# Small products, diagonal builds and state rows moved in a pool, conv and attention trunk on one core

### What does this kernel compute?

```python
def pool_mix(u, n_hist, w, scale):           # windows 2, 4, 8, 16, one for each 256 channels
    cs = cumsum(u) with a leading zero row
    diffs = [(cs[hi] - cs[lo]) / cnt - u[n_hist:] for each group's window]
    return einsum('btgc,gcd->btgd', stack(diffs), w) * scale

def conv_module(h, hist, w_in, b_in, dw, dw_b, ln_g, ln_b, w_out, b_out):
    a = h @ w_in + b_in
    glu = a[..., :D_MODEL] * jax.nn.sigmoid(a[..., D_MODEL:])
    full = jnp.concatenate([hist, glu], axis=1)
    c = depthwise_conv(full, dw, width=31) + dw_b
    c = jax.nn.silu(layernorm(c, ln_g, ln_b))
    return c @ w_out + b_out, full[:, -CONV_HIST:]

xp = xp + mixer(rmsnorm(xp, norm_mix[i]))    # the same for the sample rows xs
xp = xp + swiglu(rmsnorm(xp, norm_ffn[i]), w_gate[i], w_up[i], w_down[i])
```

### Which lines change?

- Conv stage, TensorE: history batches 2 and 3 move from behind tile 1 to behind tile 2; the mean products of tiles 4, 5 and 2 (first half) go ahead of the wait for the sum tile; the squares of tiles 1 and 3 are added into those of 2 and 4 by GpSimd, so that six tiles of squares are multiplied and not eight; six products of 512 columns without a reader (`keep_warm`) follow; in the first output tile the products with `mix_hi` no longer wait for `mix_lo`.
- Conv stage, GpSimd: the four diagonals are built before additions 1, 6, 11 and 20 of its second tile, and no longer three before the first and one before addition 20.
- Pool stages, TensorE: part of the history products go between bands. In the first pool stage a `keep_warm` is put in and band 2 comes ahead of the second half of the history.
- First pool stage: VectorE computes the state rows at its end, and GpSimd stores them after its sums of squares.

```diff
+DIAGONALS_AT = (1, 6, 11, 20)
@@ pool, TensorE
                 bands(0)
-                bands(1)
                 if q == 0:
+                    bands(1)
                     start_vecs(5, 0, 1)
                     pe.wait_ge(hist_in, 16)
                     pe.wait_ge(bands_in, 16)
-                    history(0, 0, KT).then_inc(hist_done, 1)
+                    history(0, 0, 4)
+                    pe.wait_ge(tp_taken, 5)
+                    keep_warm(acc[:, 3, :], x_rows[:, 0, 0:512])
+                    bands(2)
+                    history(0, 4, KT).then_inc(hist_done, 1)
+                    samples()
+                    start_tile(6, 4, bank6, 6)
                 else:
-                    history(1, 4, KT).then_inc(hist_done, 1)
-                samples()
-                if q == 0:
-                    start_tile(6, 4, bank6, 6)
-                bands(2)
+                    history(1, 4, 6)
+                    bands(1)
+                    history(1, 6, KT).then_inc(hist_done, 1)
+                    samples()
+                    bands(2)
                 bands(3)
@@ conv, TensorE (ScalarE takes the batches in the same order)
-                    if i == 1:
+                    if i in (1, 2):
                         pe.wait_ge(hist_in, 48)
-                        for b in range(4):
+                        for b in range(2 * i - 2, 2 * i):
...
+                sources = [conv[:, 4, :], conv[:, 5, :], conv[:, 2, :], sq[:, 1, :], conv[:, 6, :]]
+                last_tile = conv[:, KT - 1, :]
+                pe.wait_ge(conv_pe_ready, 2)
+                mean_of(sources[0], 0)
+                mean_of(sources[1], 0)
+                pe.wait_ge(prod_added, (TAPS - 1) * len(POOL_TILES))
+                mean_of(sources[2], 0)
                 pe.wait_ge(conv_summed, 2)
-                mean_of(tile_sum, 0)
-                pe.wait_ge(prod_added, (TAPS - 1) * len(POOL_TILES))
+                mean_of(sources[3], 0)
                 pe.wait_ge(conv_pe_ready, 3)
-                for k in (4, 5, 2, 6):
-                    mean_of(conv[:, k, :], 0)
+                mean_of(sources[4], 0)
                 stacked(3, acc[:, 2, :])
...
-                for k in range(KT):
-                    pe.wait_ge(csq, k + 1)
+                for k in (0, 2, 4, 5, 6, 7):
+                    if k in (2, 4):
+                        pe.wait_ge(csq_added, k // 2)
+                    else:
+                        pe.wait_ge(csq, k + 1)
                     for h in range(2):
                         last = pe.matmul(pair[:, h, 0:HALF], avg[:], glu[:, k, h * HALF:(h + 1) * HALF],
                                          start=k == 0, stop=k == KT - 1)
                 last.then_inc(cvar, 1)
+                for _ in range(6):
+                    keep_warm(acc[:, 3, :], const[:, C_DIST:C_DIST + SEQ])
...
                             if i == 0:
+                                pe.wait_ge(mix_hi_ok, MIX["conv"] + t + 1)
+                                for w in (w_hi, w_lo):
+                                    for h in range(2):
+                                        pe.matmul(acc[:, h, 0:HALF], w[0][:, t * P:(t + 1) * P], mix_hi[:, t, h * HALF:(h + 1) * HALF],
+                                                  start=t == 0 and w is w_hi, stop=False)
                                 pe.wait_ge(mix_lo_ok, MIX["conv"] + t + 1)
-                            last = tile_products(At(m0 + i), t, At(u + i).slot(2), mix_hi[:, t, :], mix_lo[:, t, :], t == 0, t == KT - 1)
+                                for h in range(2):
+                                    last = pe.matmul(acc[:, h, 0:HALF], w_hi[0][:, t * P:(t + 1) * P],
+                                                     mix_lo[:, t, h * HALF:(h + 1) * HALF], start=False, stop=t == KT - 1)
+                            else:
+                                last = tile_products(...)
@@ pool, VectorE
-                dve.wait_ge(gains_in[q], 32)
-                if q == 0:
-                    dve.wait_ge(rows_in[4], 16)
-                else:
+                if q:
                     dve.wait_ge(tp_taken, TP["end"])
-                x_tok, xs_tok, _, _, out = POOL_IN[q]
-                for here, rows, col in (...): dve.scalar_tensor_tensor(...).then_inc(state_ready, 1)
+                    state_rows(1)
...
                 split(At(u + 3))
+                if q == 0:
+                    dve.wait_ge(rows_in[4], 16)
+                    state_rows(0)
@@ GpSimd
-                state_rows(q)
+                if q:
+                    state_rows(1)
                 add_squares(6 * q + 1)
+                if q == 0:
+                    state_rows(0)
...
-                    if t == 1:
-                        pool_e.wait_ge(taps_in, 256)
-                        for j in range(3):
-                            diagonals(j)
                     for w in range(1, TAPS):
                         p = (TAPS - 1) * t + w - 1
-                        if t == 1 and w == 20:
-                            pool_e.wait_ge(tile_stacked, 1)
-                            diagonals(3)
+                        if t == 1 and w in DIAGONALS_AT:
+                            j = DIAGONALS_AT.index(w)
+                            if j == 0:
+                                pool_e.wait_ge(taps_in, 256)
+                            if j == 3:
+                                pool_e.wait_ge(tile_stacked, 1)
+                            diagonals(j)
...
+                for k in (2, 4):
+                    pool_e.wait_ge(csq, k + 1)
+                    pool_e.tensor_tensor(glu[:, k, 0:T], glu[:, k - 1, 0:T], glu[:, k, 0:T], ALU.add).then_inc(csq_added, 1)
```

More of the change, by code:

```diff
@@ L387, in trunk_step @@
         taps_ready, taps_in, glu_in = sem("taps_ready"), sem("taps_in"), [sem(f"glu_in{n}") for n in range(2)]
-        conv_summed = sem("conv_summed")
+        conv_summed, csq_added = sem("conv_summed"), sem("csq_added")
         diag_ready, tile_stacked = sem("diag_ready"), sem("tile_stacked")
@@ L825, in mean_of @@
                     return pe.matmul(acc[:, h, 0:HALF], avg[:], src[:, h * HALF:(h + 1) * HALF],
-                                     start=src is tile_sum, stop=src is last_tile)
-                tile_sum, last_tile = sq[:, 1, :], conv[:, KT - 1, :]
+                                     start=src is sources[0], stop=src is last_tile)
+                sources = [conv[:, 4, :], conv[:, 5, :], conv[:, 2, :], sq[:, 1, :], conv[:, 6, :]]
[5 more added lines that the diff above has]
+                mean_of(sources[2], 0)
                 pe.wait_ge(conv_summed, 2)
-                mean_of(tile_sum, 0)
-                pe.wait_ge(prod_added, (TAPS - 1) * len(POOL_TILES))
+                mean_of(sources[3], 0)
                 pe.wait_ge(conv_pe_ready, 3)
-                for k in (4, 5, 2, 6):
-                    mean_of(conv[:, k, :], 0)
+                mean_of(sources[4], 0)
                 stacked(3, acc[:, 2, :])
                 pe.wait_ge(conv_summed, 4)
-                mean_of(tile_sum, 1)
-                for k in (4, 5, 2, 6):
-                    mean_of(conv[:, k, :], 1)
+                for src in sources:
+                    mean_of(src, 1)
                 pe.wait_ge(rstd_ready, 3)
@@ L853, in conv_mixer @@
                 pe.wait_ge(evacuated, m0)
+                assert u % 2 == 0 and m0 % 2 == 0
                 for k in range(KT + 2):
@@ L857, in conv_mixer @@
                             if i == 0:
-                                pe.wait_ge(mix_lo_ok, MIX["conv"] + t + 1)
-                            last = tile_products(At(m0 + i), t, At(u + i).slot(2), mix_hi[:, t, :], mix_lo[:, t, :], t == 0, t == KT - 1)
+                                pe.wait_ge(mix_hi_ok, MIX["conv"] + t + 1)
[3 more added lines that the diff above has]
+                                                  start=t == 0 and w is w_hi, stop=False)
+                                pe.wait_ge(mix_lo_ok, MIX["conv"] + t + 1)
+                                for h in range(2):
+                                    last = pe.matmul(acc[:, h, 0:HALF], w_hi[0][:, t * P:(t + 1) * P],
+                                                     mix_lo[:, t, h * HALF:(h + 1) * HALF], start=False, stop=t == KT - 1)
+                            else:
+                                last = tile_products(At(m0 + i), t, At(u + i).slot(2), mix_hi[:, t, :], mix_lo[:, t, :], t == 0, t == KT - 1)
                             if t == KT - 1:
@@ L1584, in update, with state_rows @@
                         split(At(u + 2))
+                def state_rows(q):
+                    dve.wait_ge(gains_in[q], 32)
+                    x_tok, xs_tok, _, _, out = POOL_IN[q]
+                    for here, rows, col in ((slice(96, P), x_tok[96:P, 3, :], 3), (slice(0, DEC), xs_tok[:], 4)):
+                        dve.scalar_tensor_tensor(out[here, :], rows, tok[here, RSTD + col:RSTD + col + 1], gain_rows[here, :],
```

(11 more changed lines are left out.)

### Where does the old version spend its time?

The page is one execution under the profiler, slowest core; times in us unless marked ns, Lnnn a source line. Parts: engine busy times, 40 slices in busy tenths (PEclk is TensorE's granted clock), DMA queues, the critical chain, the costliest instruction groups (busy, mean ns, idle before and its releaser), DMA issues.

```text
span 2155.2 us, 42235 instructions
## 1 busy us (share of the span) xinstructions
PE 2104.7 (98%) x17502; PEld 2040.9 (95%) x17502; DVE 1001.2 (46%) x1374; ACT 912.3 (42%) x1218; POOL 258.8 (12%) x251
## 2 busy tenths in 40 slices
PE   8999999999899999999999979999999999999999
PEld 7999999998499999999999859999999999999999
DVE  5444443367664444433466646444442264444322
ACT  5434432265454334322777744434432254343221
POOL 4000001059320000010111123000001120000000
PEclk9999999999999999999999999999999999999999
DMA  5332323244223333332532333333333313332332
GB/s 180 93 93 88 97 84 91 70 119 111 72 69 88 96 89 88 92 89 83 168 122 83 132 134 90 88 97 88 90 90 89 109 45 98 88 97 88 96 99 62
DMA packets 349435, 207.24 MB, mean 96 GB/s; under 512 B 9385, under 2 KB 340041, under 8 KB 349300
## 3 DMA queue, kind: packets, MB, share of 16 engines
q1 hardware_dynamic: 345476, 198.26, 31.1%
q0 software_dynamic: 3472, 6.96, 0.9%
q10 hardware_dynamic: 384, 0.55, 0.1%
HBM read 194.53 MB, written 8.60 MB: 94 GB/s over the span
## 4 chain that ended last, share of the span: by engine, by line
PE 92%; ACT 2%; DVE 2%; POOL 2%; issue 1%; DMA 0%; SPq 0%; ACTq 0%; POOLq 0%; DVEq 0%
PE acc L563 84%; POOL conv L2116 1%; PE pair L904 1%; PE pair L644 1%; PE bank L792 1%; PE bank L924 1%; PE pair L879 1%; DMA gain_rows<-in_norm_mix 0%; PE acc L959 0%; ACT w_hi L1135 0%; PE pair L1073 0%; PE bank L914 0%; ACT s_buf L1405 0%; PE acc L825 0%; PE acc L948 0%
## 5 line engine op out<-in xcount | busy, mean ns | idle before, releaser
L563 PE MATMUL acc<-xin_hi,w_hi 128*128 128x260 f32 x3456 | 985.6, 285 | 7.7 <-DVE w_lo L1548 6.6
L563 PE MATMUL acc<-xin_hi,w_lo 128*128 128x260 f32 x3456 | 979.8, 284 | 0.0
L563 PE MATMUL acc<-xin_lo,w_hi 128*128 128x260 f32 x3456 | 976.8, 283 | 0.0
L1135 ACT ACTIVATE w_hi<-raw 128x1024 fp32r<-128x1024 f32 (+1 forms) x332 | 345.0, 1039 | 987.7 <-PE acc L563 986.3
L563 PEld LDWEIGHTS acc<-xin_hi,w_hi 128*128 128x128 f32 x3456 | 653.8, 189 | 21.5 <-issue 13.8
L563 PEld LDWEIGHTS acc<-xin_hi,w_lo 128*128 128x128 f32 x3456 | 653.4, 189 | 0.0
L563 PEld LDWEIGHTS acc<-xin_lo,w_hi 128*128 128x128 f32 x3456 | 653.2, 189 | 0.2
L1548 DVE TENSOR_TENSOR w_lo<-raw,w_hi 128x1024 fp32r<-128x1024 f32 (+1 forms) x332 | 409.4, 1233 | 349.1 <-ACT w_hi L1135 349.1
L563 PE MATMUL acc<-h_hi,w_hi 128*128 128x260 f32 x1408 | 398.9, 283 | 0.0
L563 PE MATMUL acc<-h_lo,w_hi 128*128 128x260 f32 x1408 | 398.7, 283 | 0.0
L563 PE MATMUL acc<-h_hi,w_lo 128*128 128x260 f32 x1408 | 398.1, 283 | 0.0
(11 more groups left out here) (345 smaller groups left out, 1849.0 us busy)
## 6 DMA issues: line engine op xcount, KB each, us to landing
raw<-in_ffn_w_gate SPq DMA_DIRECT2D x88, 512.0 KB, 3.9
raw<-in_ffn_w_up SPq DMA_DIRECT2D x88, 512.0 KB, 3.9
raw<-in_ffn_w_down SPq DMA_DIRECT2D x64, 512.0 KB, 4.0
raw<-in_ffn_w_down SPq DMA_DIRECT2D x32, 384.0 KB, 3.5
raw<-in_attn_w_qkv SPq DMA_DIRECT2D x24, 512.0 KB, 4.0
raw<-in_conv_w_in SPq DMA_DIRECT2D x16, 512.0 KB, 4.0
raw<-in_conv_w_out SPq DMA_DIRECT2D x8, 512.0 KB, 4.2
in_mix<-in_cache_k SPq DMA_DIRECT2D x8, 512.0 KB, 5.2
```

Of the source, the lines that this page charges most:

```text
L563: last = pe.matmul(acc[:, b, 0:HALF], w[:, w_tile * P:(w_tile + 1) * P], v[:, h * HALF:(h + 1) * HALF], start=start and t == 0, stop=stop ...
L1135: act.activation(w_hi[n.slot(2)][:, 0:cols], raw[:, n.slot(4), 0:cols], ACT.Copy).then_inc(split_hi, 1)
```

### How long did it take before?

| | |
|---|---|
| median of 3 runs | 2155.46 us (2152.72 to 2158.25) |
| the profiled execution's own time, its span | 2157.05 us, 2155.2 us |
| granted TensorE clock over the span | 0.986 |
| busy: PE, DVE, ACT, POOL | 98%, 46%, 42%, 12% |
| chain that ended last, share by engine | PE 92%, ACT 2%, DVE 2%, POOL 2% |
| DMA | 207.24 MB, mean 96 GB/s |

### Faster or slower?

Change in run time: -0.43%.

| | before | after |
|---|---|---|
| median | 2154.36 us (6 runs, 2152.72 to 2158.65) | 2144.71 us (6 runs, 2140.05 to 2147.86) |
| ratio, 95% interval | | 0.9957 [0.9946, 0.9969] |
| profiled execution, its span | 2157.05, 2155.2 us | 2140.05, 2138.3 us |
| mean granted clock over the span | 0.986 (13 later runs: 0.987 to 0.990, mean 0.9884) | 0.992 to 0.996, mean 0.9937 |

What follows compares the result with a forecast made beforehand. TensorE, busy for 98% of the span, was taken as the bound, so gains could come only from its waits and half-clock stretches. The terms summed to 19.5 us, taken as 18 us: 2137.5 us, range 2128 to 2148.

Steps and rivals of the forecast that it cites:

- The direction: Whole kernel: faster, chance 0.93; within 0.3% had 0.05 and slower 0.02.
- the one on the conv loop: Conv loop: spreading GpSimd's diagonal builds and splitting the history batches shorten TensorE's waits and half clock, 10 us together.
- The spread builds: Conv loop: builds one at a time fit mostly into slack, sparing TensorE's w_lo wait and half clock; 6.5 of 8.3 us.
- took 1.5 us off for it: Conv loop: some gain given back where nearly full GpSimd and VectorE set the pace; sum 19.5 us taken as 18.
- The history batches: Conv loop: split over two tiles, they save part of a 2.5 us wait and 2.2 us of clock loss; 3.5 us.
- The end of the conv stage: End of conv stage: mean products moved ahead, fewer squares and warming products together gain 3 us.
- the mean products ahead: End of conv stage: mean products moved ahead of a wait gain about 1.5 us.
- The squares with GpSimd's two additions: End of conv stage: two of eight product pairs dropped, but waiting for two GpSimd additions ends squares about 0.8 us later.
- The warming products: End of conv stage: they fill the 6.4 us mix_lo wait, against about 5.8 us at half clock; 2.4 us gained.
- The first pool stage: First pool stage: without state rows ahead, the next band product starts sooner, against a slow stretch of about 9.5 us; 4.5 us.
- The second pool stage: Second pool stage: a stretch costing 3.4 us comes back if smaller clusters hold the clock; 2 us, with some doubt.

### Why was the prediction half right?

The forecast was 2137.5 us, 18 us under before, with a range of 2128 to 2148 us. Measured were 2144.71 us, 9.3 us less by the ratio (0.9957, interval 0.9946 to 0.9969). The direction was right; the failed step is the one on the conv loop, which counted 10 of the summed 19.5 us. The medians show nothing of it, and the traces 0.3 to 3.1 us: a wait of TensorE was priced at its full length, where a second chain through GpSimd and VectorE ended the loop only 0.6 us sooner.

The main cause of the measured gain is that TensorE spends less time at half clock, and the cuts that bring this are in the pool stages and at the end of the conv stage. Averaged over executions, the granted clock was 0.9884 in the kernel before (2153.7 us). With the pool stages alone changed it was 0.9905, and the kernel took 2149.0 us (ratio 0.9985, 0.9972 to 0.9998). With the pool stages and the end of the conv stage changed, but the conv loop as before, it was 0.9936, and the kernel took 2143.3 us (0.9953, 0.9939 to 0.9966), all of what the full change brings at 0.9937. Where the clock is the same, so is the time: at 0.991 one execution of the kernel before took 2149.4 us, and two with the pool stages changed took 2149.6 and 2148.4 us.

Span times one minus the mean clock gives 25.0 us before and 13.6 us after, a difference of 11.4 us for a gain of 9.3. It is an upper bound, since half clock costs nothing while TensorE is idle: without the warming products the clock fell from 0.9937 to 0.9918, 4 us by this sum, and the median rose by 0.9 us.

- **The spread builds, 6.5 us forecast: 0.6 us in the trace, none in the median.** I had priced them by TensorE's wait of 5.3 us for a late weight split and the half clock behind it. With the three builds put back in a row the wait (5.9 us) and the half clock (0.50 from 505 to 510 us) returned, and the kernel took 2143.2 us, no more than the changed kernel's 2144.7 (ratios 0.9954 and 0.9957, each good to some 3 us). With the builds spread TensorE was 6.5 us ahead at the second of its four diagonal sums and had 0.6 us of it left 30 us later, at the end of VectorE's sum: 3.2 us went in a wait for shifted copies, 1.5 us in half clock behind it, and 1.1 us in a longer wait for VectorE. The chain of waits from 490 to 555 us names GpSimd's additions for 55.4% and VectorE's taps for 17.4%. In the kernel before, and with the builds back in a row, TensorE's own lines are 62% of it. So TensorE did set the end of the loop there, but another chain was only 0.6 us shorter. Leaving out two builds, 4 us of GpSimd, brought VectorE's sum 3.8 us forward; leaving out eight taps, 6.2 us of VectorE, brought it 4.4 us forward. The wait of TensorE was worth no more than the distance to that other chain. I had seen that both engines are nearly full, and took 1.5 us off for it in the whole sum where some 6 were due for the builds alone.
- **The history batches, 3.5 us forecast: none to 2.6 us in the traces, none in the median.** The wait of 2.5 us went in every run with the batches split. With it and the row of builds back the kernel took 2143.3 us. The half clock behind the wait, of which I counted a part, comes in some executions, in two of the three profiles that have the wait: VectorE's sum ended 130.0 us into the stage where it took up to 3.4 us, 128.5 us where it took up to 1.7 us, and 127.2 us without it. Against the 127.4 us with the batches split and the builds in a row that is a loss of up to 2.6 us, and none without half clock: the wait of 2.5 us by itself cost nothing that shows.
- **The end of the conv stage, 3 us forecast: more by the medians, 2.5 to 3 us by the traces.** Adding it to the changed pool stages took 5.7 us off (2149.0 to 2143.3 us, on two chips; 6.9 us by the ratios). From VectorE's sum to the next stage the traces show 80.0 and 76.5 us with the old form and 74.1 to 77.0 with the new, depending on where the clock falls. Of its terms, the mean products ahead gave 1.3 us (from the sum to the squares 14.2 us in the old form and 12.9 us in the new, both without half clock), close to the 1.5 forecast. The squares with GpSimd's two additions were no loss of 0.8 us: from the first of them to the first output product it is 13.0 us against 13.7, since that product no longer waits for `mix_lo`. But in three of six profiles of the new form, the changed kernel's own among them, the clock falls during the squares, which makes it 14.4 us; in neither of the two of the old form does it. The warming products bring 0.3 us in the trace and 0.9 us in the median, not 2.4: ScalarE feeds a tile only every 1.4 us, full clock or not.
- **The first pool stage, 4.5 us forecast: 4.9 us in one pair of traces, less on average.** Of seven profiled executions with the new order five are clean (the next stage starts at 44.3 to 45.0 us, before at 49.3), and two are at half clock for 13 us and more and start it at 50.7 and 53.9 us. Those two wait 1.6 and 0.5 us for the history rows, a DMA, in the midst of small products; but two of the clean ones wait 0.6 us there as well, so what decides between them stays open. The mean of the seven is 46.8 us, a gain of 2.5 us over the one profile of the kernel before.
- **The second pool stage, 2 us forecast: 3.2 us** in the traces (from token means to the next means 39.9 us before, 36.7 us after, and the same in five more profiles; 38.4 us with the pool stages alone).

The Trainium skill's page "TensorE: Matmul & The Clock Gate" says in Part 1 that what the gate looks at isn't aligned to the kernel's start, so that the same kernel shows a different count of cold products from one run to the next. The executions here agree in that they differ: ten of one kernel have mean clocks from 0.987 to 0.993 and times from 2156.0 down to 2144.8 us.

What stays open: where the 5.7 us of the medians at the end of the conv stage come from, since the traces show half of it and each term alone is below what these runs resolve. Part may be the clock's luck in the first pool stage, whose code is the same in both kernels; the fastest executions of the two, 2144.8 and 2142.6 us, are only 2.2 us apart. That isn't shown.

### What carries over to other kernels?

Before a wait of the busiest engine is counted as gain, ask what the end of that stage waits for: if a second chain through other engines is almost as long, the wait only moves, and the gain is the distance between the two. And where the clock falls in some executions, one profile shows one draw; size the half clock by the mean granted clock of many executions, and by what the engine did before it fell, not by one trace's windows.

### What did the runs show of the hardware?

- Time follows the mean clock within one kernel: 2140.05 us at 0.996 and 2147.86 us at 0.992, with the same instructions. Ten executions of one kernel spread over 11 us, and its ratio to the kernel before still has an interval of 0.0026, or 5.6 us.
- Half clock began within 0.6 us of the end of waits of TensorE of 1.6, 2.5 and 2.7 us (for history rows, for history batches, for VectorE's sum), though not each time that one of these waits was there.
- In the conv loop VectorE's subtraction of a split mostly takes some 2.2 us while GpSimd adds (in single cases between 1.2 and 2.7 us), and 1.22 us in a gap of GpSimd:

```profile
537.52 2.21 DVE L1573 TENSOR_TENSOR w_lo<-raw,w_hi 128x1024 fp32r<-128x1024 f32 x1 [0.56 <-ACT w_hi L1160]
...
546.59 1.22 DVE L1573 TENSOR_TENSOR w_lo<-raw,w_hi 128x1024 fp32r<-128x1024 f32 x1
```

  The Trainium skill's "GPSIMD Engine Reference", Key points, says that GpSimd shares its SBUF interfaces with VectorE and that VectorE instructions with two SBUF inputs contend with it; the subtraction has two, and the trace agrees. It is one more way in which the two lists of the conv loop are coupled.
